# Where the normalisation scale of the mixing stage is applied, the order around both feed-forwards, and four banks for transposes

**Profile.** One profiled execution on the slowest core, in us unless ns is written; L12 is line 12 of the kernel. 1 busy time (PEld: TensorE's weight loads), 2 busy tenths in 40 slices (PEclk: granted clock), 3 DMA queues, 4 the chain that ended last, 5 costly groups with the idle time before them and its releaser, 6 DMA issues.

```text
span 1633.6 us, 26248 instructions
## 1 busy us (share of the span) xinstructions
PE 1573.2 (96%) x9124; PEld 1365.2 (84%) x9124; DVE 1254.7 (77%) x2147; ACT 802.7 (49%) x1222; POOL 104.4 (6%) x68
## 2 busy tenths in 40 slices
PE   8999899999999999999999999899997999989998
PEld 6888798899998888888888888788886977778886
DVE  5575679989997777677777777788886887677887
ACT  5544445457775333344444444544445664444443
POOL 0000277600000000000000000000000000000000
PEclk9999999999999999999999999999998999989999
DMA  6545344532324555555555555455552522335552
GB/s 225 187 155 180 130 155 165 193 108 104 129 103 162 199 187 198 187 179 199 180 190 195 180 194 200 153 204 180 189 190 100 178 104 104 131 140 194 191 181 102
DMA packets 39386, 270.43 MB, mean 166 GB/s; under 512 B 4881, under 2 KB 5393, under 8 KB 7074
## 3 DMA queue, kind: packets, MB, share of 16 engines
q1 hardware_dynamic: 37440, 266.45, 46.2%
q10 hardware_dynamic: 1890, 3.24, 0.6%
HBM read 268.62 MB, written 1.05 MB: 165 GB/s over the span
## 4 chain that ended last, share of the span: by engine, by line
PE 88%; DVE 8%; ACT 2%; issue 1%; DMA 0%; DVEq 0%; SPq 0%; ACTq 0%
PE ps L696 56%; PE ps L729 16%; PE ps L731 7%; PE ps L948 4%; DVE wlo L544 2%; PE ps L682 1%; PE ps L728 1%; ACT whi L523 1%; DVE XT L1742 1%; DVE arena L2272 0%; PE ps L1103 0%; PE ps L915 0%; DMA X<-in_x 0%; ACT arena L1235 0%; PE ps L1163 0%
## 5 line engine op out<-in xcount | busy, mean ns | idle before, releaser
L729 PE MATMUL ps<-XT,whi 128*128 128x512 f32 x1200 | 433.1, 401 | 2.0 <-DVE wlo L544 2.0
L696 PE MATMUL ps<-XT,whi 128*128 128x256 f32 x1696 | 312.0, 299 | 2.7 <-DVE wlo L544 2.6
L731 PE MATMUL ps<-XT,wlo 128*128 128x256 f32 x1050 | 296.6, 282 | 0.0
L523 ACT ACTIVATE whi<-raw 128x1024 fp32r<-128x1024 f32 x182 | 191.2, 1058 | 184.7 <-PE ps L696 154.2
L696 PE MATMUL ps<-whi,HAh 128*128 128x512 f32 x696 | 273.6, 393 | 8.2 <-DVE HAl L2135 4.9
L696 PE MATMUL ps<-wlo,HAh 128*128 128x512 f32 x696 | 272.1, 391 | 0.0
L696 PE MATMUL ps<-whi,HAl 128*128 128x512 f32 x696 | 271.9, 391 | 0.0
L696 PEld LDWEIGHTS ps<-XT,whi 128*128 128x128 f32 x1696 | 264.7, 194 | 3.5 <-issue 2.3
L729 PEld LDWEIGHTS ps<-XT,whi 128*128 128x128 f32 x1200 | 224.8, 190 | 47.7 <-DVE wlo L544 2.2
L544 DVE TENSOR_TENSOR wlo<-raw,whi 128x1024 fp32r<-128x1024 f32 x162 | 196.5, 1222 | 79.7 <-ACT whi L523 78.2
L731 PEld LDWEIGHTS ps<-XT,wlo 128*128 128x128 f32 x1050 | 200.6, 191 | 5.8
(11 more groups left out here) (284 smaller groups left out, 2081.0 us busy)
## 6 DMA issues: line engine op xcount, KB each, us to landing
raw<-in_experts SPq DMA_DIRECT2D x128, 1024.0 KB, 4.8
raw<-in_panels SPq DMA_DIRECT2D x58, 1024.0 KB, 4.8
raw<-in_ffa SPq DMA_DIRECT2D x33, 1024.0 KB, 4.8
raw<-in_ffb SPq DMA_DIRECT2D x33, 1024.0 KB, 4.8
arena<-in_row_post ACTq DMA_DIRECT2D x3, 512.0 KB, 3.8
X<-in_x SPq DMA_DIRECT2D x2, 512.0 KB, 5.5
arena<-in_row_ln ACTq DMA_DIRECT2D x2, 256.0 KB, 3.9
arena<-in_row_post SPq DMA_DIRECT2D x1, 512.0 KB, 5.6
```

The costliest lines, as they stand in the source:

```text
L523: act.activation(whi[:, buf(p), :], half(item_of(p), p % 2), ACT.Copy).then_inc(part_hi, 1)
L696: last = pe.matmul(out, x if w_moving else w, w if w_moving else x, start=start and n == 0, stop=stop and n == 2)
L729: last = pe.matmul(out, wh[:, k], XT[:, k], start=k == 0, stop=k == NK - 1)
L731: pe.matmul(out[:, T:], wl[:, k], XTh[:, k], start=False, stop=False)
```

**Starting point.**

- median of 3 runs: 1632.48 us (1632.27 to 1634.13)
- profiled execution, time: 1635.3 us
- profiled execution, span: 1633.6 us
- TensorE (PE) busy: 1573.2 us, 96%
- VectorE (DVE) busy: 1254.7 us, 77%
- ScalarE (ACT) busy: 802.7 us, 49%
- chain that ended last: PE 88%, DVE 8%, ACT 2%
- mean granted clock of TensorE: 0.984

**Computes.**

```python
def rms_norm(x, g):
    y = xf * lax.rsqrt(jnp.mean(xf * xf, axis=-1, keepdims=True) + EPS)
    return (y * g).astype(x.dtype)

def hybrid_layer(x, ...):
    h = rms_norm(x, ffn1_pre_g)
    x = x + 0.5 * rms_norm(swiglu(h, ffn1_w_gate, ffn1_w_up, ffn1_w_down), ffn1_post_g)
    h = rms_norm(x, mix_pre_g)
    q, k, v, z, xbc, dt = jnp.split(h @ w_in, IN_SPLITS, axis=-1)
    attn = diff_attention(q, k, v, lam, attn_subln_g, lambda_init)
    ssm = ssd_mixer(z, xbc, dt, conv_w, conv_b, dt_bias, a_log, d_skip, ssm_norm_g)
    mixed = jnp.concatenate([attn, ssm], axis=-1) @ w_out
    x = x + rms_norm(mixed, mix_post_g)
    h = rms_norm(x, ffn2_pre_g)
    return x + 0.5 * rms_norm(swiglu(h, ffn2_w_gate, ffn2_w_up, ffn2_w_down), ffn2_post_g)

# in ssd_mixer: xbc = silu(causal_depthwise_conv(xbc, conv_w, conv_b)), width 4
#               dt = softplus(dt + dt_bias)
```

**Modification.** The mixing stage now transposes the unscaled residual, and may begin when the post-norm has written the first half of the features for each token tile. The scale is spread over the partitions by TensorE after the first part of `xb0`, copied to `RSB2`, and multiplied in where a panel leaves PSUM: on VectorE for `dt`, `xb` (which ScalarE copied before), `aq` and `ak`, and as the scale of ScalarE's activation for `av` and `zz`. The last tap is now computed by ScalarE from the copy in SBUF, after VectorE's multiply. In `conv(0)` the place in VectorE's order moves behind the dt chain. In the feed-forwards the first gate and up products are reduced before the scales are there, the banks of gate and up swap places, the scales are spread at another point in the last one, and the scaled residual of the first one is written later. Transposes of eight stages use four banks where most of the later ones used two.

Core of the diff (the counts of `x_piece`, the loads and two declarations are left out where nothing else stands beside them):

```diff
@@ -164,7 +164,7 @@
 _feed_forward(0, "fa")
 _use(("dt", "dve"))
 for _j in range(3):
-    _by_feature(f"xb{2 * _j}", f"xb{2 * _j + 1}", "act", "act")
+    _by_feature(f"xb{2 * _j}", f"xb{2 * _j + 1}", "dve", "dve")
 _by_feature("aq0", "aq1", "dve", "dve")
 _use(("cum", "act"), *[(f"ss{i}", "act") for i in range(4)], ("cb", "dve"))
 _by_feature("ak0", "ak1", "dve", "dve")
@@ -225,6 +225,13 @@
 for _name, _k in TSTAGES:
     T_AT[_name] = _n
     _n += _k
+
+FOUR_BANKS = {"n1", "ya", "yb", "mg", "n2", "ffa", "mix", "ffb"}
+T_BANK = []
+for _name, _k in TSTAGES:
+    for _j in range(_k):
+        _i = T_AT[_name] + _j
+        T_BANK.append((6, 7, 4, 5)[(_j + 2 * (_name == "yb")) % 4] if _name in FOUR_BANKS else 6 + _i % 2)
 
 STREAMS = {"n1": (0, "norm1"), "ya": (0, "gla"), "yb": (4, None), "mg": (0, None), "n2": (0, "norm2"),
            "ffa": (0, "ffa"), "mix": (0, "mix"), "att": (0, "subln"), "ssm": (0, "ssm"), "ffb": (0, "ffb")}
@@ -458,14 +465,12 @@
             return bank(name)
 
         def t_bank(stage, j):
-            i = T_AT[stage] + j
-            return ps[:, (6, 7, 4, 5)[i % 4] if i < T_AT["idx"] else 6 + i % 2]
+            return ps[:, T_BANK[T_AT[stage] + j]]
 
         def t_claim(pe, stage, j):
 
-            i = T_AT[stage] + j
-            i -= 4 if i < T_AT["idx"] + 2 else 2
-            if i >= 0:
+            i = before_in(T_BANK, T_AT[stage] + j)
+            if i is not None:
                 t_read_wait(pe, i)
 
         def t_read_wait(eng, i):
@@ -1016,16 +1021,21 @@
             def feed_forward(s0, base, outs):
                 fb = base
 
+                def scales():
+                    pe.wait_ge(rs_ready, 4 if base else 2)
+                    spread_scales(1, bank(outs[3]))
+
                 def gate_up(f, p, lo, b, wait_bank=True, spread=False):
+                    if spread and base:
+                        scales()
                     pe.wait_ge(part_lo, lo)
                     if wait_bank:
                         pe.wait_ge(fa_ready, f + (fb - 1))
-                    u_wide(ps[:, 4 + 2 * b], p).then_inc(part_used, 1)
-                    if spread:
-                        pe.wait_ge(rs_ready, 3 if base else 2)
-                        spread_scales(1, bank(outs[3]))
+                    u_wide(ps[:, 6 - 2 * b], p).then_inc(part_used, 1)
+                    if spread and not base:
+                        scales()
                     pe.wait_ge(part_lo, lo + 1)
-                    u_wide(ps[:, 5 + 2 * b], p + 1).then_inc(gu_done, 1)
+                    u_wide(ps[:, 7 - 2 * b], p + 1).then_inc(gu_done, 1)
 
                 def down(f, p, lo, b, start=False, stop=False):
                     pe.wait_ge(part_lo, lo)
@@ -1060,7 +1070,7 @@
             feed_forward(S_FFA, 0, [f"fa{i}" for i in range(4)])
 
 
-            transposes("mix", tiles(XN2, NK), norm=1)
+            transposes("mix", tiles(X, NK), pieces=lambda n: pe.wait_ge(x_piece, n + 1))
             new_stream("mix")
             pe.wait_ge(small_split, 2)
             claim(pe, "dt")
@@ -1070,7 +1080,14 @@
                 last = products(bank("dt")[:, 0:T], (HAh[:, 0, c], HAl[:, 0, c]),
                                 (XTh[:, k], XTl[:, k], XTh[:, k]), False, k == 0, k == NK - 1)
             last.then_inc(main_done, 1)
-            by_feature(["xb0"], S_XB)
+            claim(pe, "xb0")
+            claim(pe, "xb2")
+            for c in range(2):
+                pe.wait_ge(part_lo, S_XB + c + 1)
+                u_part(bank("xb0")[:, T * c:T * c + T], S_XB + c).then_inc(main_done if c else part_used, 1)
+                if c == 0:
+                    pe.wait_ge(rs_ready, 3)
+                    spread_scales(1, bank("xb2"))
             read_out(pe, "dt")
             t_claim(pe, "dtt", 0)
             for tt in range(NT):
@@ -1443,14 +1460,18 @@
             norm_squares(2, tiles, [lambda: read_out(act, "ex1"), lambda: read_out(act, "ex3")])
             norm_squares(3, [XN2[:, tt, :] for tt in range(NT)], [lambda: act.wait_ge(yf_ready, 1), lambda: act.wait_ge(yf_ready, 2)])
             norm_roots(2)
+            split_to(S_FFA + 3)
             norm_roots(3)
-            act.dma_start(PG, row_post[1:2, :].broadcast_to([P, D])).then_inc(post_in, 16)
-            act.dma_start(WD, w_dt).then_inc(mix_in, 16)
-            act.dma_start(CONV, conv_cols).then_inc(mix_in, 16)
-            act.dma_start(SMALL, row_small.rearrange("(o a) n -> o a n", o=1).broadcast_to([P, 3, SSM_H]))\
-               .then_inc(mix_in, 16)
-            act.dma_start(LAM, row_lam.rearrange("(o a) n -> o a n", o=1).broadcast_to([P, 4, AT_D]))\
-               .then_inc(mix_in, 16)
+
+            def mixing_loads():
+
+                act.dma_start(PG, row_post[1:2, :].broadcast_to([P, D])).then_inc(post_in, 16)
+                act.dma_start(WD, w_dt).then_inc(mix_in, 16)
+                act.dma_start(CONV, conv_cols).then_inc(mix_in, 16)
+                act.dma_start(SMALL, row_small.rearrange("(o a) n -> o a n", o=1).broadcast_to([P, 3, SSM_H]))\
+                   .then_inc(mix_in, 16)
+                act.dma_start(LAM, row_lam.rearrange("(o a) n -> o a n", o=1).broadcast_to([P, 4, AT_D]))\
+                   .then_inc(mix_in, 16)
 
             def feed_forward(s0, base):
 
@@ -1464,6 +1485,10 @@
                 silu(0, 0)
                 split_to(s0 + 7)
                 silu(1, 1)
+                if base:
+                    act.dma_start(PG, row_post[3:4, :].broadcast_to([P, D])).then_inc(post_in, 16)
+                else:
+                    mixing_loads()
                 with act.Fori(1, NF // 2 - 1, 1) as i:
                     for s in range(2):
                         f, p = i * 2 + s, s0 + 2 + 3 * s
@@ -1492,20 +1517,18 @@
                                         [lambda i=i: take(f"{name}{i}") for i in range(4)])
             warm_root(2)
             norm_stats(4, *products_of("fa"))
+            stream_hi("mix")
             norm_stats(5, tiles, [lambda: act.wait_ge(x_half, 2), lambda: act.wait_ge(x_new, 4)])
             act.dma_start(PG, row_post[2:3, :].broadcast_to([P, D])).then_inc(post_in, 16)
-            stream_hi("mix")
 
             def conv_first(j):
 
-                b = take(f"xb{j}")
-                act.activation(XRAW[:, 2 * j:2 * j + 2, CONVW - 1:], b.rearrange("p (c t) -> p c t", c=2), ACT.Copy)\
-                   .then_inc(xraw_in, 1)
-                for q in range(2):
-                    c = 2 * j + q
-                    last = act.activation(XBC[:, c, :], b[:, T * q:T * q + T], ACT.Identity,
+                split_to(limit(USE_PART[f"xb{j}"]))
+                act.wait_ge(xraw_in, j + 1)
+                for c in range(2 * j, 2 * j + 2):
+                    last = act.activation(XBC[:, c, :], XRAW[:, c, CONVW - 1:], ACT.Identity,
                                           scale=CONV[:, c, CONVW - 1:CONVW], bias=CONV[:, c, CONVW:CONVW + 1])
-                read_done(last)
+                last.then_inc(conv_begun, 1)
 
             def conv_act(j):
                 act.wait_ge(conv_out, j + 1)
@@ -1551,6 +1573,8 @@
 
             decays(0)
             decays(1)
+            rs5 = [nst[:, 1, 8 + tt:9 + tt] for tt in range(NT)]
+            act.wait_ge(rs_ready, 3)
             split_to(S_AV + 1)
             for r in range(4):
                 split_to(S_AV + r + 2 + (r == 3))
@@ -1563,12 +1587,12 @@
                 last.then_inc(att_exp, 1)
             for tt in range(NT):
                 b = take(f"av{tt}")
-                read_done(act.activation(AV[:, tt, :], b, ACT.Copy))
+                read_done(act.activation(AV[:, tt, :], b, ACT.Copy, scale=rs5[tt]))
             def z_gate(j):
 
                 for tt in range(NT):
                     b = take(f"zz{2 * j + tt}")
-                    read_done(act.activation(Z[:, tt, 512 * j:512 * j + 512], b, ACT.Silu))
+                    read_done(act.activation(Z[:, tt, 512 * j:512 * j + 512], b, ACT.Silu, scale=rs5[tt]))
 
             z_gate(0)
             for g in range(2):
@@ -1697,7 +1720,7 @@
                             dve.scalar_tensor_tensor(X[:, tt, c], XN2[:, tt, c], nst[:, i % 2, 8 + tt:9 + tt],
                                                      X[:, tt, c], ALU.mult, ALU.add).then_inc(x_piece, 1)
                 if pieces == "by features":
-                    dve.wait_ge(x_piece, 4)
+                    dve.wait_ge(x_piece, 4 if i == 4 else 8)
                     dve.sem_inc(x_half, 1)
                     dve.sem_inc(x_new, 1)
                 if pieces:
@@ -2092,16 +2115,16 @@
             dve.wait_ge(final_in, 16)
             for tt in range(NT):
                 dve.tensor_tensor(XN2[:, tt, :], X[:, tt, :], FG, ALU.mult).then_inc(yf_ready, 1)
-            norm_root(2)
-            mean, first, second = nst[:, 1, 4:6], nst[:, 0, 8:10], nst[:, 1, 8:10]
-            link(dve.tensor_tensor(mean, first, first, ALU.mult))
-            dve.wait_ge(norm_sq, sum(NORM_PARTS[:4]))
```

(118 more changed lines are left out.)

**Outcome.** The kernel needs nearly the same time, 0.42% less.

| | before | after |
|---|---|---|
| median | 1632.48 us | 1625.89 us |
| all runs | 1628.64 to 1636.51 us | 1624.11 to 1628.53 us |
| profiled execution, span | 1633.6 us | 1624.8 us |
| TensorE busy | 1573.2 us | 1568.0 us |
| mean granted clock | 0.984 | 0.989 |

The ratio of the times is 0.9958, with a 95% interval of 0.9941 to 0.9975: 0.42% faster, about 6.8 us. The two profiled executions differ by 8.8 us.

What follows compares the result with a forecast made beforehand. It took TensorE to wait on VectorE chains at three hand-overs, with VectorE's loop nearly as long as TensorE's in the convolution; 12 us gain against near 13 us cost gave 1634 us, 8 times in 10 between 1626 and 1641.

Steps and rivals of the forecast that it cites:

- The hand-over of the mixing stage gives 4.4 us: Before the mixing stage, TensorE's wait for the scaled residual falls from 7.6 us to 3.2 us, giving 4.4 us.
- Four banks remove 1.06 us twice and 1.5 us once, and the earlier reduction some 4 us: Transpose pauses go at mixing and both feed-forwards; earlier gate and up reduction saves 3 us, earlier rounding 1 us more.
- The convolution loop of VectorE grows to 6.8 us a panel: In the convolution, 4.99 us plus a 0.69 us multiply and about 1.1 us waiting for ScalarE, over 5.80 us before.
- All that this loop is longer reaches TensorE, 4 us over the last four panels: VectorE's extra 1 us a panel all delays TensorE, as weight remainders stand behind the convolution: 4 us over four panels.
- A 6 us stall before the fourth panel: TensorE runs out of work: two convolutions, both multiplies and a ScalarE round trip precede the fourth panel's remainders; 6 us.
- The cost is near 13 us: Mixing part: 4 us over four panels, 6 us stall, 2 us at half clock after it, 0.3 us spreading scales.
- The sum is 1 to 2 us slower: Whole kernel: 12 us of gain against near 13 us of cost; chance of slower 0.36.
- The strongest way to the other side: In the mixing part, VectorE's backlog overlaps TensorE's slack and costs only 6 us, giving 1626 us; chance of faster 0.28.

**Why the prediction was wrong: the clock at the hand-overs.**

What made the kernel faster. The two feed-forwards save 10.6 us (5.5 us and 5.2 us from trace to trace). Their first gate and up products are now reduced before the normalisation scales arrive, and the transposes ahead of them no longer pause. TensorE waits 5.9 us less in them, and the same 988 matmuls in each keep it busy for 4.8 us less, since less of them runs at a granted clock of 0.50. The mixing part gives 4.3 us at its hand-over and takes 10.2 us in the convolution panels. With only the mixing part undone the changed kernel took 1620.0 us in place of 1625.9 us, so that part is a loss of nearly 6 us, and all of the gain, and more, comes from banks and feed-forwards.

Point by point:

- *The hand-over of the mixing stage gives 4.4 us.* Right: 4.32 us, from a wait of 7.6 us to one of 3.3 us. Behind it, up to the transposes of dt, the forecast had 1.06 us for the pause less 0.3 us for spreading the scales, and the traces have 2.16 us. The rest fits the clock: before, it stayed at 0.50 until 8.4 us behind the start of the transposes, after, until 4.6 us behind it.
- *Four banks remove 1.06 us twice and 1.5 us once, and the earlier reduction some 4 us.* This is the step that failed. For the two feed-forwards it comes to 6.6 us (1.5, 1.06, 3 and 1), and they gave 10.6 us. As lengths of waits the terms were close: 5.9 us. The forecast took each wait at its own length and put the half clock around it at nothing. Before, the clock fell to 0.50 for 3.4 us in the transposes of the first feed-forward, behind their pause, and for 3.4 us more behind a wait of 2.0 us for a weight remainder; at the last feed-forward it was at 0.50 for about 10 us, 2.2 us of them in waits. After, that is 0, 0 and 3.4 us. A step of the gate and up products takes 0.64 us at 0.50 and 0.35 us at 1.00, and the matmuls of both feed-forwards took 4.8 us less in all (190.84 to 188.05 us, and 190.71 to 188.75 us). The forecast used the clock only as a cost. The Trainium skill, "TensorE: Matmul & The Clock Gate", section "HAM oscillation — how this bites in real kernels", tells of a kernel in which TensorE waits between bursts of matmuls and the next burst starts at the low clock. The traces agree in part: 0.50 came around or soon behind the waits of 2.0 and 3.2 us, but in the kernel before the clock stayed at 1.00 behind a wait of 2.5 us in the last feed-forward.
- *The convolution loop of VectorE grows to 6.8 us a panel.* Right: 6.76 us, from 5.80 us, with 1.17 us of waiting for ScalarE in it.
- *All that this loop is longer reaches TensorE, 4 us over the last four panels.* Too much: behind the long stall TensorE waited 0.52, 0.78 and 0.76 us, 2.1 us together. For one panel it was itself at half clock and had no excess to wait for.
- *A 6 us stall before the fourth panel.* Right: 5.90 us, at a place where the kernel before waited 0.81 us. With convolution 0 moved forward the stall was 3.28 us, so VectorE's order sets it.
- *The cost is near 13 us.* Its own terms come to 12.3 us (4, 6, 2 and 0.3). From the transposes of dt to aq 10.2 us were measured: 5.1 us more stall, 2.1 us of the loop, one new wait of 0.7 us, and 2.4 us more for the same 332 matmuls (40.27 to 42.64 us), with the clock at 0.50 behind the stall.
- *The sum is 1 to 2 us slower.* By its own terms, 12.0 us against 12.3 us, it would have been 0.3 us. With the measured sizes it is 17.1 us of gain (5.48, 4.32, 2.16, 5.16) against 10.2 us of cost, 6.9 us faster, which agrees with the medians. Both sides were off in the same direction. The strongest way to the other side was put at 1626 us, which was the time, but by luck: VectorE's backlog did cost 10 us and not 6 us, and the gain was 17 us and not 12.

What was open in the loss is settled by filling the loop. With convolution 0 early and a remainder computed while ScalarE works, the convolution panels (dt to aq) took 43.65 us in place of 51.45 us, with all the added multiplies still in them. The median of that kernel, 1621.4 us, is less sharp, and does not separate it from the kernel without the mixing part (1620.0 us).

Not settled is how the gain splits between the banks and the order of the reductions. Four banks alone brought 2.7 us in their stretches of one trace, but 7.2 us by the medians; the new order on top of them 11.0 us by the traces and 6.5 us by the medians. The clock moves between executions: in stretches of the same code it was 0.91 over 20 us in one and 1.00 in another. At the last feed-forward the kernel with convolution 0 early had 6.8 us at 0.50 where the changed kernel had 3.4 us, though they are the same there. So the clock's 4.8 us are what these two executions show. For the first feed-forward (2.8 us) all five traces with the new order agree; for the last (2.0 us) they don't. What made the clock fall at one wait and not at another is not shown either.

**What to carry to other kernels.**

A wait of TensorE can cost time at half clock beside its own length, so look at the granted clock around each gap before pricing its removal. Where work is moved from one engine to another inside a loop, count the round trips: a multiply of 0.68 us on VectorE made the turn 0.96 us longer (5.80 to 6.76 us), because it put ScalarE's step between two of VectorE's own, with 1.17 us of waiting, and independent work set into that wait brought the turn back to 5.74 us. When several edits are timed as one, time them apart: here a part that lost nearly 6 us was hidden in a whole that won 6.8 us.

**What the runs showed of the hardware.**

The clock falls in some executions and not in others over a stretch with the same code. From VectorE's first scaling of the query panel to the last feed-forward the time was 134.04, 134.16 and 133.95 us in three profiled executions (the kernel before, the changed one with convolution 0 early, the changed one with two banks) and 132.49, 132.35 and 132.36 us in three others (the changed kernel, four banks alone, the changed one without its mixing part). For two of them, windows of TensorE (busy, clock), the kernel before:

```profile
1382.00:1402.00 20.00, 18.32 (x98) 0.91 0.16 53
```

and the kernel with banks alone:

```profile
1378.00:1398.00 20.00, 16.97 (x99) 1.00 0.15 53
```

The 0.91 is 3.6 us at half clock, and such a dip is worth some 1.5 to 1.7 us of time, the difference between the two groups. Two more of the kind come at 160 to 180 and 180 to 200 us, 0.91 each in the kernel before and 1.00 with banks alone. These dips go with the 3.9 us between those two in stretches that the edit leaves alone. They are also why a change of 2 us (convolution 0 moved forward: 1625.7 us against 1625.9 us, with 1.9 us less in its own stretch) can't be read from medians of five runs, while the stretch in the trace shows it. The Trainium skill, "TensorE: Matmul & The Clock Gate", section "What's actually happening", says that the number of matmuls at the low clock at a kernel's start varies from run to run of the same kernel. What these traces show is like it, in the middle of kernels that share the code: 0.91 in one and 1.00 in the other.

The clock can rise while TensorE does nothing but transposes. With the mixing part undone it fell to 0.50 in the wait of 3.2 us ahead of the last feed-forward, and rose to 1.00 during the sixteen transposes behind that wait, which took 3.48 us. Sixteen of them took 3.82 us at 0.50 and 2.57 us at 1.00, the waits between them included.
